# One input tile loaded as two halves on two DMA queues, with the small constants issued behind it

**Profiler page.** The page is one execution under the profiler, slowest core; times in us unless marked ns, Lnnn a source line. Parts: engine busy times, 40 slices in busy tenths (PEclk is TensorE's granted clock), DMA queues, the critical chain, the costliest instruction groups (busy, mean ns, idle before and its releaser), DMA issues.

```text
span 200.9 us, 3900 instructions; the slowest of 8 cores (200.0 to 200.9 us)
## 1 busy us (share of the span) xinstructions
PE 190.6 (95%) x1468; PEld 177.3 (88%) x1468; DVE 126.8 (63%) x323; ACT 103.3 (51%) x242; POOL 36.3 (18%) x68
## 2 busy tenths in 40 slices
PE   7969999999999999999999999999999999999960
PEld 7869785999899999999999999999999999999940
DVE  3868959498219568299555555555555555555563
ACT  2467867875798714617444444444444444446310
POOL 2406069903230371400000000000000000000003
PEclk9999999999999999999999999999999999999995
DMA  5999998798199999999999999999999745000003
GB/s 197 179 297 262 387 309 293 252 326 287 46 259 279 325 330 339 339 325 338 339 332 352 324 343 334 320 305 316 349 324 342 293 140 175 3 0 0 2 0 104
DMA packets 9850, 50.54 MB, mean 252 GB/s; under 512 B 1236, under 2 KB 1508, under 8 KB 6760
## 3 DMA queue, kind: packets, MB, share of 16 engines
q1 hardware_dynamic: 9504, 50.15, 77.8%
q10 hardware_dynamic: 328, 0.15, 0.4%
HBM read 49.77 MB, written 0.52 MB: 250 GB/s over the span
## 4 chain that ended last, share of the span: by engine, by line
PE 86%; DMA 5%; DVE 4%; POOL 1%; SPq 1%; issue 1%; POOLq 0%; ACT 0%; DVEq 0%
PE ps L723 38%; PE ps L650 7%; DMA xt<-in_x 5%; PE ps L733 5%; PE ps L735 5%; PE ps L734 5%; PE ps L508 4%; PE ps L553 2%; PE ps L557 2%; PE ps L554 2%; PE ps L702 2%; PE ps L446 2%; PE ps L491 2%; PE ps L467 2%; PE ps L473 2%; PE ps L591 1%
## 5 line engine op out<-in xcount | busy, mean ns | idle before, releaser
L723 PEld LDWEIGHTS ps<-x1T,wup 128*128 128x128 f32 x672 | 78.3, 190 | 1.8
L723 PE MATMUL ps<-x1T,wup 128*128 128x130 f32 x672 | 78.8, 275 | 0.0
L1255 ACT ACTIVATE wdn_hi<-wdn 128x1024 fp32r<-128x1024 f32 x22 | 23.2, 1059 | 36.6 <-PE ps L735 36.6
L1064 DVE TENSOR_TENSOR gated_lo<-gated,gated_hi 128x128 fp32r<-128x128 f32 x22 | 6.4, 292 | 34.3 <-ACT gated_hi L1288 34.3
L933 DVE TENSOR_TENSOR wdn_lo<-wdn,wdn_hi 128x1024 fp32r<-128x1024 f32 x22 | 26.8, 1219 | 0.0
L405 POOL TENSOR_TENSOR rstd<-ve,half_neg 128x1 f32<-128x1 f32 x1 | 0.6, 553 | 111.4 <-DVE ve L1085 111.4
L733 PE MATMUL ps<-wdn_hi,gated_hi 128*128 128x512 f32 x44 | 19.1, 435 | 0.0
L1277 ACT ACTIVATE conved<-ps,par 128x128 f32<-128x128 f32 x42 | 16.8, 446 | 1.6 <-PE ps L723 1.6
L735 PE MATMUL ps<-wdn_hi,gated_lo 128*128 128x512 f32 x44 | 17.4, 395 | 0.0
L734 PE MATMUL ps<-wdn_lo,gated_hi 128*128 128x512 f32 x44 | 17.3, 393 | 0.0
L1046 DVE SCALAR_TENSOR_TENSOR conved<-ps,par,conved 128x128 f32<-128x128 f32 x42 | 14.6, 350 | 2.9 <-ACT conved L1277 1.9
(11 more groups left out here) (175 smaller groups left out, 316.5 us busy)
## 6 DMA issues: line engine op xcount, KB each, us to landing
wup<-in_w_up SPq DMA_DIRECT2D x22, 1024.0 KB, 13.2
wdn<-in_w_dn SPq DMA_DIRECT2D x22, 512.0 KB, 9.9
wo<-in_w_o SPq DMA_DIRECT2D x1, 4096.0 KB, 16.4
xt<-in_x SPq DMA_DIRECT2D x4, 512.0 KB, 8.5
wq<-in_w_q SPq DMA_DIRECT2D x4, 512.0 KB, 12.8
wfour<-in_w_four SPq DMA_DIRECT2D x1, 2048.0 KB, 24.0
bias<-in_bias SPq DMA_DIRECT2D x2, 768.0 KB, 17.6
wkv<-in_w_kv SPq DMA_DIRECT2D x4, 256.0 KB, 15.8
```

Source lines behind the costliest of these rows:

```text
L723: last = pe.matmul(ps[:, UP_BANKS[f % 3][part], 0:T], wup[s][:, k, part * P:(part + 1) * P], x1T[:, k, :], start=k == 0, stop=k == KT - 1)
L1255: act.activation(wdn_hi[f % HI_SLOTS][:], wdn[s][:], ACT.Copy).then_inc(w_hi, 1)
```

**Old kernel.**

- time, median of 2 runs: 204.49 us (203.17 to 205.8)
- profiled execution: 203.04 us, span of its slowest core 200.9 us
- spans of the 8 cores: 200.0 to 200.9 us
- mean granted clock of TensorE, by core: 0.988 to 0.995 of full speed
- busy: PE, PEld, DVE, ACT, POOL: 95%, 88%, 63%, 51%, 18%
- chain that ended last, by engine: PE 86%; DMA 5%; DVE 4%; POOL 1%; SPq 1%
- the chain's DMA share, by line: xt<-in_x 5%
- queue q10 (ScalarE's): 328 packets, 0.15 MB
- queue q1 (SyncE's): 9504 packets, 50.15 MB

**Computes.**

```python
def encode(x, ...):                       # two sequences of 512 tokens, D_MODEL = 1024
    x = layer_norm(x, ln_in_g, ln_in_b)
    return encoder_layer(x, ...)          # DEPTH = 1

def encoder_layer(x, ...):
    h = x @ w_in                          # columns q | k | v | fourier
    attn = windowed_gqa(q, k, v, rel_table, sink)     # |q - k| <= 128
    four = fourier_mix(f, w_f)                        # over all 512 positions
    mix = concat([rms_norm(attn, g_attn), rms_norm(four, g_four)]) @ w_o
    x = layer_norm(ALPHA * x + mix, ln1_g, ln1_b)
    return layer_norm(ALPHA * x + conv_ffn(x, w_up, conv_w, conv_b, w_down), ln2_g, ln2_b)
```

**Change tried.** Tile 1 (128 x 1024, f32) is loaded as two transfers of 512 columns, one on each queue, and both count on the same semaphore, so the statistics wait for 32 instead of 16. ScalarE's queue issues its half ahead of `x_ends`. ScalarE then waits until both halves have landed before it issues `cst` and `halor`. Nothing else is altered.

```diff
-            load_x(1)
+            sp.dma_start(xt[:, 1, 0:512], x[1][:, 0:512]).then_inc(x_in[1], 16)
             load_x(0)
             load_q(0)
             load_x(2)
...
             def tile_stats(i):
                 t = TILE_ORDER[i]
-                stats(i + 1, t, xt[:, t, :], x_in[t], 16)
+                stats(i + 1, t, xt[:, t, :], x_in[t], 32 if t == 1 else 16)
...
         def _(act):
+            act.dma_start(xt[:, 1, 512:D], x[1][:, 512:D]).then_inc(x_in[1], 16)
             act.dma_start(x_ends[:], ends).then_inc(x_ends_in, 16)
+            act.wait_ge(x_in[1], 32)
             act.dma_start(cst[:], early).then_inc(early_in, 16)
             act.dma_start(halor[:], halo_row).then_inc(halo_in, 16)
```

**Effect.** Run time went up by 2.4%.

The changed kernel takes 208.74 us (median of 11 runs), against 203.74 us for the kernel before (median of 10). The ratio is 1.0242, with a 95% interval of 1.021 to 1.0274: slower by 5.0 us. The profiled execution took 209.43 us, and the spans of its cores are 203.5 to 206.5 us, against 200.0 to 200.9 us before. Disturbed executions are left out of the ratio.

What follows compares the result with a forecast made beforehand. The prediction took the start of tile 2's statistics on VectorE as the bound. An earlier landing of tile 2 and late constants, with slack used up, summed to -0.5 to +0.7 us: 204.0 us forecast, range 202.4 to 206.0 us.

Steps and rivals of the forecast that it cites:

- strongest way to the slower side: Late bias rows meet full queues, take 10 us and start tile 2's statistics at 15 us: about 2 us more, 206.3 us.
- the landing of tile 2: Load of tile 2, at 13.12 us before: the same bytes move, so it lands 0 to 0.5 us earlier.
- the term for the constants: Constants issued at about 4.7 us land at 10.8 and 12.8 us, holding VectorE until 10.8 and about 13 us.
- the path from there: From tile 2's statistics the chain runs over engines to the end, so only the start of these statistics counts.
- 1.72 us of slack: VectorE's wait for tile 2 before its statistics, expected to cover the later edge rows and be used up by the constants.
- the delay of the edge rows: Edge rows queue behind half a tile and may land 1 us later than 3.14 us, pushing the own tile's work back.
- short packets: Small constants' packets blamed for 115 GB/s at 6 to 7 us; later issue moves the slow stretch to about 7 to 10 us.

**Why the prediction was wrong.**

**The main cause is the wait ahead of the two small constants.** With that wait alone added to the kernel before, and the own tile one transfer again, the kernel took 208.72 us, as long as with the whole change (208.74 us; the ratios to the kernel before are 1.023 and 1.0242). The wait puts two transfers in a row: the own tile lands at 5.5 us on the mean of the cores, and only then does ScalarE's queue issue the column constants (`cst`), which need 8.2 to 9.8 us more. VectorE's first instruction that uses them (L788) started at 9.99 us on the mean of the cores before, and at 14.49 us after; TensorE's first products with `wq`, which need what VectorE makes from there, at 11.40 and 15.44 us. The wait also holds the bias rows (`halor`) and ScalarE's own first instructions. That the column constants bind among these is read from the chain that ended last, which runs through them on all eight cores of the changed kernel; no run held them back alone.

**Right in part: late constants hold VectorE, and tile 2 lands a little earlier.** The prediction let the constants go out late and hold VectorE, and its strongest way to the slower side was this mechanism, at 206.3 us. It named the bias rows as the load that binds; the trace shows no wait for them, and 3.28 us for the column constants on the slowest core. It put the landing of tile 2 at 0 to 0.5 us earlier: from the same issue time, tile 2 took 10.3 us on the mean of the cores before and 9.8 us after. Nothing waited for it any more.

**Wrong: the term for the constants.** It let them go out at 4.7 us and take the 6.1 us that they took before, so that VectorE would be held until 10.8 us. They went out at 4.3 to 7.0 us, by the core, because the half tile on ScalarE's queue took 3.4 to 6.2 us. They then took 8.2 to 9.8 us, against 6.0 to 7.7 us before. On the means, 0.8 us of the error is in the issue (5.5 us) and 2.9 us in the duration (9.0 us). The 6.1 us were those of one core and near the lowest of the eight (mean 6.8 us), and a duration read for an issue at 1.4 us was used for a later one.

**Wrong: the path from there.** The prediction counted only what reached the statistics of tile 2, which 1.72 us of slack protected. They did come later, at 16.55 us on the mean of the cores against 12.83 us, but they are not on the chain after the change. It goes from the constants over VectorE's share of the own window straight to TensorE's first products with `wq`; on the slowest core VectorE, done with tile 2's statistics, waits 1.17 us for TensorE. The slack was also read on the slowest core alone. On cores 0, 3, 5 and 6 before the change VectorE did not wait for tile 2 at all, and the first products with `wq` started 0.96 us after L788, as they do on every core after it, so there nothing behind L788 took up any lateness.

**Wrong: the delay of the edge rows.** It was put at 1 us, inside the same slack. They landed 1.9 us later on the mean of the cores (5.34 against 3.44 us). With the split alone, and the constants issued without the wait, the kernel took 206.74 us, 2.5 us more than before. On the slowest core of that run the late edge rows held TensorE, which transposes them ahead of the first products with `wq`. This does not add to the cost of the wait, since the whole change took no longer than the wait alone: both hold the same first products, and the later of the two decides.

**Missing: the clock.** Work that comes late leaves TensorE idle. On the slowest core it is idle at 14 to 15 us, and the granted clock is then 0.53 and 0.50 (1.2 instead of 2.4 GHz) while the first 16 products with `wq` run, in 3.49 us against 2.03 us. With 12 more warm-up matmuls VectorE's first use of the constants came no earlier (14.52 us), all eight cores had the full clock at 16 to 17 us, and the kernel took 207.5 us. So the clock is about 1.2 us of the loss or more, as the added matmuls themselves held the first products on three cores. The page "TensorE: Matmul & The Clock Gate" of the Trainium skill names in its section "Terms" a hardware monitor that gates the clock by how busy TensorE is; the run with more warm-up agrees.

**The sum.** On the slowest cores, the first products with `wq` start 4.75 us later (16.43 against 11.68 us) and 16 of them take 1.46 us longer. Of these 6.2 us the spans show 5.6 us (206.5 against 200.9 us), so about 0.6 us is won back further on. On the mean of the cores the first products start 4.0 us later and the spans are 4.4 us longer. These are single executions; the times say 5.0 us. The forecast of -0.5 to +0.7 us had less than a fifth of the first term and nothing of the second. Most of its range was the scatter between executions, and its upper end of 206.0 us lay below its own strongest way to the slower side.

**No gain from two queues.** With the wait alone, the single transfer of the own tile had landed at 5.45 us on the mean of the cores; in two halves on two queues it had landed at 5.50 us. The Trainium skill says in "DMA: Bandwidth & Descriptors", section "Issuing engines are not separate DMA queues", that transfers issued by different engines run on the same 16 DMA engines and interleave, so that issuing from several saves only issue time. These two numbers agree.

**Not borne out: short packets.** The prediction put the slow stretch at 6 to 7 us (115 GB/s) on the two small constants. The slowest core of the changed kernel has 104 GB/s at 5 to 6 us, before it issues them at 6.97 us. What slows that stretch stays open, and so does why the constants take longer after the change. A later issue alone does not say it: issued at 1.85 us behind the half tile, without the wait, they took 8.6 to 11.2 us, and issued at 6.9 to 9.5 us, with the edge rows ahead of the half tile, 7.2 to 8.9 us. No run took the other transfers away.

**What to carry to other kernels.**

A small transfer that is issued only when a large one has landed starts a full latency of its own from there, and that latency may be longer than the one it had when it was issued among the first: here 8 to 10 us for 24 KB, against 6 to 8. Before a load is held back, compare the time of its first use with the time of its issue plus a latency read under the same traffic, on every core and not on the slowest alone, and follow every engine that uses it, not only the one that the chain names now. A wait on the engine that issues the load holds that engine's own work too. A late start also has a price after it: look at the granted clock where TensorE's work resumes.

**What the runs showed of the hardware that was not expected.**

- Two halves of equal size, issued within 0.01 us of each other on two queues, did not land together: on the slowest core after 3.7 us on SyncE's queue and after 6.2 us on ScalarE's, over all cores after 3.1 to 4.2 us and 3.4 to 6.2 us.
- Issuing the half tile on ScalarE's queue 0.56 us later, behind 16 KB of edge rows, moved its landing on the mean of the cores from 5.5 to 8.4 us. Why so much more than the 0.56 us was not tried.
- The granted clock fell at different times on the cores of one execution: in the changed kernel it went to 0.50 on seven of eight cores, somewhere between 9 and 20 us, and on three of them (1, 4 and 5) it was back at 1.00 before the first products with `wq`. On core 2 it stayed at 1.00, though TensorE was idle from 12 to 14 us there. In the kernel before, every core has 1.00 in each microsecond from 1 to 28 us.
